# Column groups for small products, contiguous weight chunks, unsplit first query chunks, and an output projection in parts during the last attention pair

### What does this kernel compute?

```python
h = rms_norm(x, norm1)
q_r, k_r, v_r, g_r, q_a, k_a, v_a, q_i, k_i, w_i = mixer_inputs(h, w_in, pos)   # h @ w_in: 4168 columns
o_r, s_new = retention_chunkwise(q_r, k_r, v_r, s0, ret_block)                  # 4 heads x 128
y_r = retention_output(o_r, g_r, gn_gain, x.dtype)                              # per-head norm, gain, silu gate
y_a = sparse_attend(q_a, k_all, v_all, q_i, ki_all, w_i, pos, topk)             # 8 heads x 64, top 256 / 136 keys
mix = jnp.concatenate([y_r, y_a.reshape(B, T, ATT_WIDTH)], axis=-1)
x = x + jnp.einsum('btm,md->btd', mix, w_out)
x = x + sq_relu_mlp(rms_norm(x, norm2), w_up, w_down)                           # 1024 -> 4096 -> 1024
y = rms_norm(x, norm_final)
```

### What does the change do?

- **Small products.** A new item ("sm", kind, n), counted as a product, stands ahead of the tiles of each chunk. It multiplies the 32 sample columns of x, unsplit, with the raw chunk: 8 fp32 matmuls, of which the k-th writes the 32 PSUM partitions from 32 (k mod 4), two to each group. ACT copies the 128 x 256 sums out (`zg`, shown as small_groups). Where T_SMP or T_MINE had their 24 matmuls, one fp32 matmul with a constant adds the four groups and picks 32 or 4 rows (`picked_rows`). A raw slot is free for the next chunk only after its small product too.
- **Q0 and Q1** are not split (`WHOLE`): T_OWN takes 8 fp32 matmuls on raw x and raw weights. R0 gets a raw slot of its own.
- **Contiguous chunks.** The host lays every chunk out as it stands in the slot; one DMA loads it. The first loads are ordered anew: Q0, sample columns, own rows, Q1, R0, first x tile, ..., cos and sin, then the last three x tiles (x has more slots: own and sample columns have theirs).
- **The end.** All of R3 stands before A3; heads 2 and 3 finish in A3, then one norm of all four heads. x for the residual is loaded behind A3's last outputs ("x1"). Seven of the eight 128-row blocks of the heads are turned before attention pair 3 ("mix", 0), and eight "part" products of 7 matmuls stand between the steps of that pair, each added to x by DVE. Behind it the last block is turned and takes the remaining 8 matmuls ("O"). The gain of the heads is multiplied in by DVE's copy of the turned blocks.

```diff
+WHOLE = (CHUNK_NO[("Q", 0)], CHUNK_NO[("Q", 1)])
...
+        if order is None or T_SMP in order:
+            product(("sm", kind, n))
...
+        product(("sm", "Q", j))
         product(("Q", j, T_OWN))
         product(("Q", j, T_MINE))
...
+    tl += [("prep", "q"), ("prep", T_SMP), ("rows", T_OWN), ("rows", T_MINE), ("rstd", 0)]
     product(("Q", 0, T_OWN))
+    product(("sm", "Q", 0))
+    product(("Q", 1, T_OWN))
+    tl += [("prep", 0)]
+    split_now(CHUNK_NO[("R", 0)])
+    product(("sm", "Q", 1))
     product(("Q", 0, T_MINE))
...
-    chunk("R", 3, TILE_ORDER[:3])
-    finish(2, 8)
+    chunk("R", 3)
+    later(1, ("load", CHUNK_NO[("O", 1)]))
+    later(2.5, ("load", CHUNK_NO[("O", 3)]))
+    finish(2, 2)
+    finish(3, 5)
+    later(7.5, ("rn",))
     chunk("A", 3)
-    later(1, ("load", CHUNK_NO[("O", 1)]))
     attention(3)
-    finish(3, 8.5)
-    later(7.5, ("gain",))
-    later(6.7, ("rn", 0))
-    later(11.5, ("rn", 1))
-    chunk("R", 3, TILE_ORDER[3:])
+    tl += [("x1",), ("load", FIRST_O + RAW - 1)]
+    product(("mix", 0))
+    for b in range(KT):
+        product(("part", b))
     settle()
-    tl.append(("load", FIRST_O + RAW - 1))
-    tl += [("mix", 0), ("mix", 1), ("mix", 2)]
+    tl += [("mix", 1)]
     tl += [("O", j) for j in range(4)]
...
+                elif kind == "sm":
+                    n = SMALL[item]
+                    act.wait_ge(product, PRODUCTS[item])
+                    if n > 1:
+                        act.wait_ge(product, PRODUCTS[picked(SMALL_LIST[n - 2])])
+                    copy(zg[:, :], ps[:, (TILE_USES[item] - 1) % 3, 0:CW]).then_inc(z_read, 1)
...
-                    sp.wait_ge(w_hi, prev + 1)
+                    if prev not in WHOLE:
+                        sp.wait_ge(w_hi, hi_count(prev))
...
+                    sp.wait_ge(product, raw_use(prev))
...
+                    sp.dma_start(raw(c), io["w_chunks"][c - (c > TAIL_CHUNK)].rearrange("p (k n) -> p k n", k=KT)
+                                 ).then_inc(w_in[raw_slot(c)], 16)
...
+            load_cols(T_SMP)
+            for i in range(2):
+                load_rows(i)
+            load_w(1)
+            load_w(2)
+            load_cols(0)
...
+            for t in range(4, OTHERS):
+                load_cols(t)
...
+                if item == ("x1",):
+                    sp.wait_ge(product, last_use(CHUNK_NO[("A", 3)]))
...
+            def picked_rows(item, bank):
+
+                r, name = rows(item[2]), "pick_mine" if item[0] == "Q" else "pick_all"
+                pe.wait_ge(const_in, 16)
+                pe.wait_ge(z_read, TILE_USES[("sm", item[0], item[1])])
+                return pe.matmul(ps[0:r, bank, 0:CW], con(name), zg[:, :], start=True, stop=True)
...
+                    if c in WHOLE:
+                        pe.wait_ge(xg_done[0], 1)
+                        pe.wait_ge(w_in[raw_slot(c)], loaded_count(c))
+                        for k in range(KT):
+                            ins = pe.matmul(ps[:, n % 3, 0:CW], xown[:, k, 0:P], raw(c)[:, k, :], start=k == 0, stop=k == KT - 1)
+                        ins.then_inc(product, 1)
...
+                elif kind == "sm":
+                    n, c = TILE_USES[item] - 1, CHUNK_NO[item[1:]]
+                    pe.wait_ge(xg_done[1], xg_count(T_SMP))
+                    pe.wait_ge(w_in[raw_slot(c)], loaded_count(c))
                     bank_ready(n)
-                    tile_product(c, t, n % 3, CW).then_inc(product, 1)
+                    for k in range(KT):
+                        group = slice(k % 4 * DEC, (k % 4 + 1) * DEC)
+                        ins = pe.matmul(ps[group, n % 3, 0:CW], xsf[:, k, :], raw(c)[:, k, :], start=k < 4, stop=k >= 4)
...
+                elif kind == "part":
+                    b = item[1]
+                    c = CHUNK_NO[("O", b // 2)]
+                    pe.wait_ge(w_in[raw_slot(c)], loaded_count(c))
+                    pe.wait_ge(mix_act, 1)
+                    pe.wait_ge(mix_dve, 1)
+                    if b == 1:
+                        pe.wait_ge(f_state, RET_HEADS)
+                    if b >= 4:
+                        pe.wait_ge(x1_part, b - 3)
+                    for k in range(KT - 1):
+                        ins = pe.matmul(ps[:, PART_BANKS[b % 4], 0:OWN], raw(c)[:, k, b % 2 * P:(b % 2 + 1) * P], xm[:, k, :],
+                                        start=k == 0, stop=k == KT - 2)
+                    ins.then_inc(product, 1)
...
+                    pe.wait_ge(x1_part, KT)
+                    for b in range(2):
+                        ins = pe.matmul(pair_banks(n)[:, b, 0:OWN], raw(CHUNK_NO[item])[:, KT - 1, b * P:(b + 1) * P], xm[:, KT - 1, :],
+                                        start=True, stop=True)
+                    ins.then_inc(product, 1)
...
+                    dve.wait_ge(gain_in, 16)
+                    dve.wait_ge(mix_turned, 1)
+                    for cols, src in ((slice(0, P), ps[:, 0, :]), (slice(P, OWN), ps[:, 2, 0:4 * OWN_S])):
+                        w = cols.stop - cols.start
+                        ins = dve.tensor_tensor(xm[:, 0:4, cols], src.rearrange("p (k c) -> p k c", k=4),
+                                                gcol[:, :].rearrange("p (k a) -> p k a", a=1).broadcast_to([P, 4, w]), ALU.mult)
...
+                    dve.wait_ge(product, PRODUCTS[item])
+                    dve.wait_ge(x1_in, 16)
+                    dve.tensor_tensor(x1[:, b, :], ps[:, PART_BANKS[b % 4], 0:OWN], x1[:, b, :], ALU.add).then_inc(x1_part, 1)
```

339 lines of the change are left out of this document (179 added, 160 removed).

### Where does the old version spend its time?

The page is one execution under the profiler, slowest core; times in us unless marked ns, Lnnn a source line. Parts: engine busy times, 40 slices in busy tenths (PEclk is TensorE's granted clock), DMA queues, the critical chain, the costliest instruction groups (busy, mean ns, idle before and its releaser), DMA issues.

```text
span 610.4 us, 10750 instructions; the slowest of 8 cores (607.5 to 610.4 us)
## 1 busy us (share of the span) xinstructions
PE 521.8 (85%) x4119; PEld 483.1 (79%) x4119; DVE 286.0 (47%) x620; ACT 222.9 (37%) x536; POOL 226.5 (37%) x394
## 2 busy tenths in 40 slices
...
GB/s 220 251 280 234 53 66 70 2 69 34 63 88 2 70 0 70 70 22 29 125 94 10 27 24 11 17 19 144 19 15 213 262 292 287 288 266 287 296 236 35
DMA packets 75746, 71.13 MB, mean 117 GB/s; under 512 B 4232, under 2 KB 72712, under 8 KB 75696
## 3 DMA queue, kind: packets, MB, share of 16 engines
...
## 4 chain that ended last, share of the span: by engine, by line
PE 60%; DVE 26%; ACT 5%; issue 4%; POOL 3%; DMA 2%; SPq 0%; ACTq 0%; POOLq 0%; DVEq 0%
PE psum L1149 23%; PE psum L1140 22%; DVE mask_bias L1427 6%; DVE mask_bias L1468 6%; PE psum L1311 3%; PE psum L1161 3%; DVE select_state L1471 2%; DVE select_state L1446 2%; POOL w_split L1095 2%; PE psum L1194 2%; PE psum L1280 2%; DMA w_raw<-in_w_in 2%; DVE x_split L1544 2%; ACT w_split L866 2%; PE psum L1260 2%
## 5 line engine op out<-in xcount | busy, mean ns | idle before, releaser
L1149 PE MATMUL psum<-w_split,x_split 128*128 128x256 f32 (+1 forms) x1536 | 201.0, 289 | 8.5 <-POOL w_split L1095 8.5
L1149 PEld LDWEIGHTS psum<-w_split,x_split 128*128 128x128 f32 (+1 forms) x1536 | 190.1, 184 | 11.1 <-issue 8.8
L1149 PE MATMUL psum<-w_split,own_split 128*128 128x256 f32 (+1 forms) x576 | 80.5, 301 | 30.3 <-POOL w_split L1095 20.3
L1149 PEld LDWEIGHTS psum<-w_split,own_split 128*128 128x128 f32 (+1 forms) x576 | 70.1, 173 | 37.9 <-issue 31.3
L1095 POOL TENSOR_TENSOR w_split<-w_raw,w_split 128x1024 fp32r<-128x1024 f32 (+2 forms) x14 | 50.0, 3574 | 51.8 <-ACT w_split L866 51.4
L672 POOL TENSOR_TENSOR rope_tmp<-z_tiles,sin 128x64 f32<-128x64 f32 (+1 forms) x64 | 21.8, 340 | 126.0 <-ACT z_tiles L866 125.2
L866 ACT ACTIVATE z_tiles<-psum,rms 128x256 f32<-128x256 f32 (+1 forms) x64 | 30.2, 471 | 96.6 <-PE psum L1149 92.7
L1140 PE MATMUL psum<-h,w_late 128*128 128x132 f32 x512 | 57.9, 276 | 0.0
L1140 PEld LDWEIGHTS psum<-h,w_late 128*128 128x128 f32 x512 | 57.8, 190 | 0.0
L1140 PE MATMUL psum<-u,w_late 128*128 128x132 f32 x512 | 57.8, 276 | 0.0
L1140 PEld LDWEIGHTS psum<-u,w_late 128*128 128x128 f32 x512 | 57.7, 190 | 0.0
...
## 6 DMA issues: line engine op xcount, KB each, us to landing
...
```

Source lines behind the costliest of these rows:

```text
L1149: ins = pe.matmul(ps[0:r, bank, 0:w], tile_split(t, a, k), halves[:, b, k, 0:w], start=q == 0, stop=q == len(passes) - 1)
```

### What were the times without the change?

| | |
|---|---|
| median of 2 runs | 613.43 us (613.15 to 613.71) |
| the profiled execution: time, span of its slowest core | 612.18 us, 610.4 us |
| PE, PEld busy in the span | 521.8 us (85%), 483.1 us (79%) |
| DVE, ACT, POOL busy | 286.0, 222.9, 226.5 us (47, 37, 37%) |
| moved by DMA | 71.13 MB, mean 117 GB/s |

### What was predicted before the run?

The prediction took DVE's selection to bound 104 to 228.7 us and TensorE to set the end after it. 612.2 - 3.9 (small products) - 18 (open time) - 1 (start) = 589.3 us profiled, forecast 590 us, range 577 to 606.

### Faster or slower?

New time over old: 0.949, so faster.

The changed kernel takes 583.09 us (median of 11 runs, 579.42 to 585.36) beside 613.12 us for the kernel before on the same chips: ratio 0.949, 95% interval 0.946 to 0.952. Its profiled execution took 579.35 us, with spans of 572.2 to 577.3 us; that of before took 612.18 us. One reservation: beside the last two experiments cores ran at a lower clock so often (before: 624.6 to 650.3 us) that their times are not compared, only the starts of their cores.

What follows compares the result with a forecast made beforehand.

Steps and rivals of the forecast that it cites:

- rival 1: Small products: four column groups work at once, 0.9 to 1.1 us each; 585 us, with a good start 578; chance 0.15.
- The small product: Seven small tiles after the mask: 3.0 us each becomes 2.0 plus 0.44 for the adding matmul; 3.9 us less work.
- Open time: TensorE's idle and low-clock time from 228.7 to 489 us: 43 us before, 25 after, so 18 less.
- The split waits: TensorE's waits for POOL's low weights at first tiles of chunks: 10.25 us, to go with 4.3 us of cold tiles.
- Attention waits: Attention latency that short products no longer cover: three places, 1.1 + 0.8 + 1.6 = 3.5 us charged.
- The open places of the last step: Last attention step without filling, up to the first up product: 1.1, 1.7, 1.0 and 0.7 us, 4.5 us charged.
- 10 kept in the A2 to A3 stretch: Between A2 and A3, 10 us of open time was expected to remain, part of the 25 us after.
- The start: Before the selection: Q0 and Q1 need no split, but the tail product waits for the last x tile; 1 us gained.
- the second: Small products: column groups work one after another, 3.5 us each; 598 us; chance 0.15.
- the fourth: Small products: weight loads and halves don't overlap in the groups, 8 us per product; 632 us; chance 0.06.
- the third: Open time moves into A3 and pair 3 instead of going, 10 to 14 us more; 602 us; chance 0.15.
- the fifth: Selection begins more than 6 us earlier or later, the rest as forecast; 583 or 597 us; chance 0.07.

Runs made afterwards that it cites:

- the last two experiments: Changed kernel with Q0 and Q1 split again, and changed kernel with chunks cut out of the full matrices again; whole times not compared, selection starts at 105.9 and 107.7 us.
- experiments 1: Changed kernel with all eight matmuls of a small product in one column group: 607.29 us, ratio 0.989 against the kernel before.
- experiment 2: Changed kernel with the eight matmuls of a small product ordered group by group: 584.19 us, ratio 0.952 against the kernel before.
- experiment 3: Changed kernel with the later chunks' small products not advancing the list's clock, so splits and attention steps stand as before: 608.72 us, ratio 0.992.
- experiments 4: Changed kernel with the end's order undone: three R3 tiles ahead of A3, six in pair 3, then norm, turns and whole projection: 592.63 us, ratio 0.967.
- 4b: Changed kernel with the turning of the heads and the eight parts behind attention pair 3, all else of the end kept: 600.27 us, ratio 0.979.
- experiments 5: Kernel before with contiguous chunks alone: 609.34 us, ratio 0.994; selection starts at 99.7 us in place of 103.0.
- 11: Changed kernel with chunks cut out of the full matrices again: whole time not compared; tail product starts at 49.0 us (changed 46.2), selection at 107.7 (104.6).
- run 9: Changed kernel with POOL's low halves in 512-column pieces, pair 0 two R2 tiles earlier, and x tiles loaded ahead of later-needed chunks and rows: 583.4 us, ratio 0.952.

### Why was the prediction right and where it was wrong?

The direction and the three places came out; the time is 7 us under the forecast of 590, and 10 on the profiled execution (589.3). The forecast reached from 583 to 597, and 583.09 lies at its edge, by rival 1's price for the small product and not by the one that the forecast took. The terms of the sum:

- **The small product was mis-sized.** The step that failed is that "only the second half of one group and the first of the next" overlap, priced at 2.0 us. It takes 1.07 us, since all four groups work at once (experiments 1 and 2): rival 1's price. With the adding matmul at 0.6 us the seven tiles save 7 x (3.0 - 1.07 - 0.6) = 9.3 us in place of 3.9. In the Trainium skill's page "TensorE: Matmul & The Clock Gate", Part 3, three column tiles were 2.38 times faster than one after another; here four groups give 3.64 / 1.07 = 3.4. The drain that the Trainium skill's page "TensorEngine Tiling (Array Packing)", section "Key Properties", names shows no idle time here: the products on both sides of the one at 249.82 us follow at once. What part of the 1.07 us it may take no run shows.
- **Open time** fell by 30.5 - 9.3 = 21 us against 18. The split waits went, and by the mechanism named: with the order undone, two of the three return, longer than they were (experiment 3). Attention waits cost 3.8 us in six places on this core where 3.5 were charged. At the end, the wait of 2.95 us behind the norm was charged with 4; the low clock behind it was charged with 2 and takes about 4 (turns 4.27 us, first part 3.42 where the others take 1.74). The wait for x, charged with 1, isn't there. The open places of the last step, charged with 4.5, come to about 3.9: 0.73 ahead of its product, 1.56 from that product to the last 8 matmuls, 0.60 ahead of the first part, and 1.0 at the first up products, which wait for DVE's sums (32 records in 4.61 us, 3.6 at 0.113 each). So these charges were about right. What came out better is the middle: "10 kept in the A2 to A3 stretch" is too much, for from 312 to 411 us TensorE is idle for 3.3 us at a granted clock of 1.00. What the order of the end is worth, and the parts as filling of pair 3, is shown by experiments 4 and 4b, 10 and 18 us.
- **The start came out by other terms.** The sum had 1 us gained and the selection's length fixed. The selection starts 1.6 us later on the mean (103.0 to 104.6) and is 6.6 us shorter (122.2 to 115.6). "Contiguous chunks I cost at nothing" failed: they are worth 3 us at the start (experiments 5 and 11), which something else takes back. Part of that stands behind the start of the tail product, where the prediction had 0.3 us of change. Changed kernel, the first tail product, which answers to the earlier trace rows:

```profile
47.08 6.51 PE L1254 MATMUL psum<-x_split,w_split 128*72 128x448 f32 x24 [11.04 <-DVE w_split L1628]
```

TensorE has stood idle for 7.8 to 11.0 us ahead of it on the eight cores (0.2 to 2.0 before), and in the 17 us from its start the granted clock is 0.86 to 0.91 (1.00 on six cores before, 0.90 on two): the product takes 6.9 us on the mean, 5.6 before. With the adding matmul and the sample rows' own product that now stand there too, the tail's products take 17.3 us in place of 14.8, and the way from tail product to selection is 2.1 us longer. The rest is lost ahead of the tail product, which starts 0.5 us earlier in place of 3 or more. Not by the tables (0.7 at most), the x tiles' order (run 9, 1.0 at most) or the missing split (which gains). What does it was not found; left are the other loads, and the small products among the first ones. Why the selection is shorter is told in the last section.

Summed over the means, what the forecast lacked is 5.4 us from the product, 3 from open time, 3.9 from the start; the profiled execution shows 10 of these 12, since its slowest core lies 2.3 us above the mean, that of before 0.9, and the last stage is 0.8 longer.

Of the rivals, the second (3.5 us per product) and the fourth (over 5.2) fell with the 1.07 us, the third (open time moves) with the 12.2 us of idle time, and the fifth with a selection that starts 1.6 us later, not 6. Why single runs lie between 579 and 585 us fits the selection: in the profile of experiment 2, the core with a selection of 119.3 us ended at 581.8, the others, with 115.2 to 115.7, at 573.5 to 577.9. That this holds for the other runs, which have no profile, is argued, not shown.
